# Modulation rows added after the transposition, constants and low-rank weights loaded in parts, two low-rank projections in step, two extra matmuls

## What was changed

- The constants are loaded in two parts: the identity and the small columns (134 words a partition) on ScalarE's queue, the rest ahead of the level masks on SyncE's. Three users of the rest wait for it.
- The two full modulation tables of the first part are no longer loaded; only their eight used rows each are, on ScalarE's queue. TensorE transposes them early; they are added and multiplied on 128 x 32 words after the transposition of the sums. The matmul with the identity goes.
- The low-rank weights are loaded in two halves; the first two projections go chunk by chunk together, the third comes after.
- Two matmuls of 128 x 512 whose result nobody reads stand before and after the transposition of the sums.
- ScalarE applies a Tanh to a word that nobody reads, ahead of the chunks.

```diff
@@ -53,10 +53,9 @@
 C_KK, C_KA, C_RK, C_GNG, C_GNB = (TAPS + 7 + n for n in range(5))
 C_N = TAPS + 12
 
-K_ID, K_HEAD, K_ONES, K_UPPER, K_MASK, K_IOTA = 0, 128, 256, 384, 512, 1024
-K_EPS = K_IOTA + S
-K_ONE = K_EPS + 3
-K_E2 = K_ONE + 3
+K_ID, K_EPS, K_ONE = 0, 128, 131
+K_HEAD, K_ONES, K_UPPER, K_MASK, K_IOTA = 134, 262, 390, 518, 1030
+K_E2 = K_IOTA + S
 K_N = K_E2 + E + 2
 BIG = 3.0e38
 
@@ -153,7 +152,8 @@
         xn = view(r_a, "p (g d) -> p g d", g=G)
         modT = view(r_kb[:, 0:32], "p (m r) -> p m r", m=4)
         mod0 = r_E[:, 0:512]
-        madd0, mmul0 = r_ra[:, 0:512], r_ra[:, 512:1024]
+        first = view(r_ra[0:4 * G, 0:1024], "p (n c) -> p n c", n=2)
+        first_T = view(r_ra[:, 1024:1088], "p (n m j r) -> p n m j r", n=2, m=4, j=4)
         madd, mmul = (view(r_hT[:, 1024 * n:1024 * (n + 1)], "p (b n) -> p b n", b=2) for n in range(2))
         mod = view(r_mod, "p (b n) -> p b n", b=2)
         hT = view(r_hT, "p (c t) -> p c t", c=KC)
...
@@ -335,15 +335,12 @@
 
         @block.sync
         def _(sp):
-            sp.dma_start(const, const_in).then_inc(s["in_const"], 16)
-            sp.dma_start(condT, cond_in).then_inc(s["in_cond"], 16)
             sp.dma_start(x0, x_in.rearrange("(g p) d -> p g d", p=P)).then_inc(s["in_x"], 16)
             for k in range(KC):
-                if k == 4:
-                    sp.dma_start(madd0, mod_in[0, :, 0:512]).then_inc(s["in_mod"], 16)
-                    sp.dma_start(mmul0, mod_in[1, :, 0:512]).then_inc(s["in_mod"], 16)
                 sp.dma_start(ada0[:, k, :], ada_w[k * P:(k + 1) * P, 0:2048]).then_inc(in_ada0[k], 16)
-            sp.dma_start(lora1, lora1_in).then_inc(s["in_lora"], 16)
+            for hf in range(2):
+                sp.dma_start(lora1[:, 4 * hf:4 * hf + 4, :], lora1_in[:, 4 * hf:4 * hf + 4, :])\
+                    .then_inc(s["in_lora_b" if hf else "in_lora"], 16)
             sp.dma_start(chan, chan_in).then_inc(s["in_chan"], 16)
             for d in range(2):
 
@@ -353,6 +350,7 @@
                 sp.dma_start(w2p[64 * d:64 * d + 64, d, :], w2_in[d]).then_inc(s["in_lora2"], 16)
                 sp.dma_start(a2p[64 * d:64 * d + 64, d, :], a2_in[d]).then_inc(s["in_lora2"], 16)
             sp.dma_start(g2, g2_in).then_inc(s["in_lora2"], 16)
+            sp.dma_start(const[:, K_HEAD:], const_in[:, K_HEAD:]).then_inc(s["in_rw"], 16)
             sp.dma_start(level_f, level_in).then_inc(s["in_rw"], 16)
             for n, (kind, col) in enumerate(win_cols.items()):
                 if n == 2:
@@ -518,6 +516,12 @@
                     last = pe.transpose(ps[1 + 2 * g + c // 4][:, (c % 4) * T:(c % 4 + 1) * T],
                                         xn[:, g, c * P:(c + 1) * P], ident)
                 last.then_inc(s["xT_tr"], 1)
+            pe.wait_ge(s["in_mod"], 64)
+            for n in range(2):
+                for m in range(4):
+                    last = pe.matmul(ps[5][:, n * 32 + m * 8:n * 32 + m * 8 + 8], first[:, n, m * P:(m + 1) * P],
+                                     ident[0:4 * G, 0:4 * G], start=True, stop=True)
+            last.then_inc(s["first_tr"], 1)
             pe.wait_ge(s["silu"], 1)
             for k in range(KC):
                 pe.wait_ge(in_ada0[k], 16)
@@ -525,19 +529,34 @@
                     last = pe.matmul(ps[0][32 * j:32 * j + 32, :], siluT[:, k, :], ada0[:, k, j * 512:(j + 1) * 512],
                                      start=(k == 0), stop=(k == KC - 1), skip_group_check=True)
                 last.then_inc(s["ada0_acc"], 1)
-                if k == 5:
-                    pe.wait_ge(s["madd_one"], 1)
-                    pe.matmul(ps[0], ident, madd0, start=False, stop=False, skip_group_check=True)
+
+            def keep_clock(count):
+
+                for _ in range(count):
+                    pe.matmul(ps[7], ident, xn[:, 0, 0:512], start=True, stop=True)
+
+            keep_clock(1)
             pe.wait_ge(s["mod0"], 1)
             for m in range(4):
-                last = pe.matmul(ps[5][:, m * 8:(m + 1) * 8], mod0[:, m * P:(m + 1) * P], used_rows, start=True, stop=True)
+                last = pe.matmul(ps[0][:, m * 8:(m + 1) * 8], mod0[:, m * P:(m + 1) * P], used_rows, start=True, stop=True)
             last.then_inc(s["mod0_tr"], 1)
+            keep_clock(1)
+            for k in range(KC):
+                pe.wait_ge(s["in_lora"] if k < 4 else s["in_lora_b"], 16)
+                pe.wait_ge(s["hT_a"], k + 1)
+                pe.wait_ge(s["hT_v"], k + 1)
+                for n in range(2):
+                    last = pe.matmul(bank_of(n)[:, 0:N], lora1[:, k, n * P:(n + 1) * P], hT[:, k, :],
+                                     start=(k == 0), stop=(k == KC - 1))
+                    if k == KC - 1:
+                        last.then_inc(s["l2_mm"], 1)
 
             for n, (kind, q, d, _e) in enumerate(items):
                 out = bank_of(n)
-                if n == 0:
-                    pe.wait_ge(s["in_lora"], 16)
-                    pe.wait_ge(s["modT"], 1)
+                if n < 2:
+                    continue
+                if n == Q:
+                    pe.wait_ge(s["in_rw"], 32)
                 if n >= 8:
 
                     if items[n - 8][3] == "a":
@@ -546,9 +565,6 @@
                         pe.wait_ge(s["kk"], emptied(n - 7, "v"))
                 if kind == "l1":
                     for k in range(KC):
-                        if n == 0:
-                            pe.wait_ge(s["hT_a"], k + 1)
-                            pe.wait_ge(s["hT_v"], k + 1)
                         last = pe.matmul(out[:, 0:N], lora1[:, k, q * P:(q + 1) * P], hT[:, k, :],
                                          start=(k == 0), stop=(k == KC - 1))
                 elif kind in "wa":
@@ -860,6 +876,11 @@
         @block.scalar
         def _(a):
             a_at = Steps()
+            a.dma_start(condT, cond_in).then_inc(s["in_cond"], 16)
+            a.dma_start(const[:, 0:K_HEAD], const_in[:, 0:K_HEAD]).then_inc(s["in_const"], 16)
+            for j in range(4):
+                a.dma_start(first[G * j:G * j + G], mod_in[:, 32 * j:32 * j + G, 0:512].rearrange("n r c -> r n c"))\
+                    .then_inc(s["in_mod"], 16)
             a.wait_ge(s["in_cond"], 16)
             a.activation(condS, condT, ACT.Sigmoid).then_inc(s["silu_sig"], 1)
             a.wait_ge(s["in_x"], 16)
@@ -868,6 +889,7 @@
                 a.wait_ge(s["a_step"], a_at.after("ms_x", g + 1))
             a.wait_ge(s["in_const"], 16)
             a.activation(rsx[:, 0:G], ssx[:, 0:G], ACT.Sqrt, scale=1.0 / D, bias=eps[0]).then_inc(s["rs_x"], 1)
+            a.activation(ssx[:, 2:3], ssx[:, 0:1], ACT.Tanh)
             a.wait_ge(s["xT_tr"], KC)
             a.wait_ge(s["modT"], 1)
             for c in range(KC):
...
@@ -1200,12 +1222,21 @@
             v.wait_ge(s["rs_x"], 2)
             for g in range(G):
                 v.tensor_scalar(xn[:, g, :], x0[:, g, :], rsx[:, g:g + 1], None, ALU.mult).then_inc(s["xn"], 1)
-            v.wait_ge(s["in_mod"], 32)
-            v.tensor_scalar(madd0, madd0, const[:, K_ONE:K_ONE + 1], None, ALU.add).then_inc(s["madd_one"], 1)
+            v.wait_ge(s["first_tr"], 1)
+            early = ps[5][:, 0:64].rearrange("p (n m j r) -> p n m j r", n=2, m=4, j=4)
+            v.tensor_copy(first_T[:, 0, :, 0:2, :], early[:, 0, :, 0:2, :])
+            v.tensor_copy(first_T[:, 1], early[:, 1])
+            v.tensor_scalar(first_T[:, 0, :, 2:4, :], early[:, 0, :, 2:4, :], 1.0, None, ALU.add)\
+                .then_inc(s["v_step"], v_at.mark("first_one"))
             v.wait_ge(s["ada0_acc"], KC)
-            v.tensor_tensor(mod0, ps[0], mmul0, ALU.mult).then_inc(s["mod0"], 1)
+            v.tensor_copy(mod0, ps[0]).then_inc(s["mod0"], 1)
             v.wait_ge(s["mod0_tr"], 1)
-            v.tensor_copy(modT.rearrange("p m r -> p (m r)"), ps[5][:, 0:32]).then_inc(s["modT"], 1)
+            v.wait_ge(s["v_step"], v_at.after("first_one", 1))
+            v.tensor_tensor(modT.rearrange("p m r -> p (m r)"), ps[0][:, 0:32],
+                            first_T[:, 0].rearrange("p m j r -> p (m j r)"), ALU.add).then_inc(s["v_step"], v_at.mark("modT"))
+            v.wait_ge(s["v_step"], v_at.after("modT", 1))
+            v.tensor_tensor(modT.rearrange("p m r -> p (m r)"), modT.rearrange("p m r -> p (m r)"),
+                            first_T[:, 1].rearrange("p m j r -> p (m j r)"), ALU.mult).then_inc(s["modT"], 1)
             v.wait_ge(s["modT"], 1)
             v.wait_ge(s["xT_tr"], KC)
             for c in range(KC):
@@ -1215,6 +1246,7 @@
                                 ALU.mult, ALU.add).then_inc(s["hT_v"], 1)
 
 
+            v.wait_ge(s["in_rw"], 32)
             for q in range(Q):
                 for d in range(2):
                     n = 2 * q + d
...
```

(10 more changed lines are left out.)

## The computation

```python
mod_lat = (jax.nn.silu(c) @ ada_w[l] + ada_b[l]).reshape(c.shape[0], N_MOD, D_MODEL)
...
sh1, sc1, gt1, sh2, sc2, gt2 = [mod[:, i][:, None, :] for i in range(N_MOD)]
h = rms_norm(x, p['pre_mix_g']) * (1.0 + sc1) + sh1
proj = h @ p['w_in']
...
w_raw = p['rw_w0'][d] + jnp.tanh(h @ p['rw_w1'][d]) @ p['rw_w2'][d]
...
a = jax.nn.sigmoid((p['rw_a0'][d] + (h @ p['rw_a1'][d]) @ p['rw_a2'][d]).astype(f32)).reshape(shp)
...
g = jax.nn.sigmoid(h @ p['rw_g1']) @ p['rw_g2']
```

## Baseline

| what | us |
|---|---|
| median of 3 runs | 1334.73 (1334.07 to 1335.14) |
| the profiled execution | 1337.95 |
| its span | 1336.1 |
| TensorE busy (matmul) | 1208.0 |
| VectorE busy | 449.9 |
| ScalarE busy | 202.4 |
| GpSimd busy | 135.0 |

### Its profile

The page is one execution under the profiler, slowest core; times in us unless marked ns, Lnnn a source line. Parts: engine busy times, 40 slices in busy tenths (PEclk is TensorE's granted clock), DMA queues, the critical chain, the costliest instruction groups (busy, mean ns, idle before and its releaser), DMA issues.

```text
span 1336.1 us, 15693 instructions
## 1 busy us (share of the span) xinstructions
PE 1208.0 (90%) x6062; PEld 581.3 (44%) x6062; DVE 449.9 (34%) x942; ACT 202.4 (15%) x400; POOL 135.0 (10%) x187
## 2 busy tenths in 40 slices
PE   4899998988979999999989898998989899898987
PEld 1786876776453333333323232332323233332323
DVE  0498888866232122121321212132121212212123
ACT  1411231323220110101111110111101010110102
POOL 1103656743000000000000000000000000000000
PEclk9899999999969999999999999999999999999999
DMA  9900363122939999999999999999999999999991
GB/s 360 351 26 28 143 254 127 33 95 65 374 129 389 428 429 429 427 430 426 430 428 428 429 427 430 428 429 429 427 430 427 429 429 428 429 428 429 428 428 51
DMA packets 41935, 452.99 MB, mean 339 GB/s; under 512 B 5280, under 2 KB 5424, under 8 KB 14128
## 3 DMA queue, kind: packets, MB, share of 16 engines
q1 hardware_dynamic: 41424, 451.77, 81.0%
q0 software_dynamic: 480, 0.80, 0.2%
HBM read 451.25 MB, written 1.31 MB: 339 GB/s over the span
## 4 chain that ended last, share of the span: by engine, by line
PE 45%; DMA 38%; DVE 10%; issue 3%; POOL 1%; ACT 1%; SPq 1%; DVEq 0%; ACTq 0%; POOLq 0%
DMA ring<-in_w_gu 36%; PE bank L477 19%; PE bank L508 8%; PE bank L571 4%; PE bank L626 2%; DMA front<-in_lora 2%; PE bank L761 2%; PE bank L444 2%; DVE front L1260 1%; DVE ring L1392 1%; DVE front L1160 1%; PE bank L552 1%; PE bank L673 1%; PE bank L470 1%; DVE ring L1400 1%
## 5 line engine op out<-in xcount | busy, mean ns | idle before, releaser
L477 PE MATMUL bank<-ring,front 128*64 128x512 f32 x2048 | 453.1, 595 | 23.3 <-DMA ring<-in_w_gu 23.0
L477 PEld LDWEIGHTS bank<-ring,front 128*64 128x64 f32 x2048 | 141.6, 137 | 332.6 <-issue 278.9
L1167 DVE TENSOR_SCALAR front<-bank 128x512 f32<-128x512 f32 x32 | 22.1, 691 | 488.7 <-PE bank L477 488.7
L508 PE MATMUL bank<-ring,front 128*64 128x512 f32 x512 | 125.0, 645 | 5.3 <-ACT front L855 5.3
L508 PE MATMUL bank<-front 128*64 128x512 f32 x512 | 113.4, 595 | 8.4 <-ACT front L855 8.4
L848 ACT ACTIVATE front<-front 128x512 f32<-128x512 f32 x32 | 20.1, 630 | 490.9 <-DVE front L1167 490.9
L1189 DVE COPY front<-bank 64x512 f32<-64x512 f32 x32 | 21.9, 683 | 207.1 <-PE bank L508 207.1
L508 PEld LDWEIGHTS bank<-ring,front 128*64 128x64 f32 x512 | 39.3, 147 | 80.8 <-issue 80.8
L508 PEld LDWEIGHTS bank<-front 128*64 128x64 f32 x512 | 35.3, 137 | 76.2 <-issue 64.0
L444 PE MATMUL bank<-front 128*128 128x128 f32 x544 | 66.1, 282 | 1.4 <-DVE front L1148 1.4
L444 PEld LDWEIGHTS bank<-front 128*128 128x128 f32 x544 | 64.6, 198 | 1.5 <-DVE front L1148 1.5
(11 more groups left out here) (244 smaller groups left out, 1139.7 us busy)
## 6 DMA issues: line engine op xcount, KB each, us to landing
ring<-in_w_gu SPq DMA_DIRECT2D x128, 2048.0 KB, 23.4
ring<-in_w_down SPq DMA_DIRECT2D x32, 2048.0 KB, 20.0
front<-in_w_down SPq DMA_DIRECT2D x32, 2048.0 KB, 21.8
ring<-in_ada_w SPq DMA_DIRECT2D x24, 1024.0 KB, 12.6
ring<-in_w_in SPq DMA_DIRECT2D x5, 2048.0 KB, 23.4
ring<-in_w_out SPq DMA_DIRECT2D x1, 4096.0 KB, 13.5
front<-in_x SPq DMA_DIRECT2D x2, 1024.0 KB, 6.7
front<-in_lora SPq DMA_DIRECT2D x1, 1536.0 KB, 27.6
```

The lines of the kernel that those rows point to most:

```text
L477: last = pe.matmul(ps[r][64 * hf:64 * hf + 64, :], xT[:, k, S * q:S * q + S], wgu[:, k, r * F + hf * 512:r * F + hf * 512 + 512], start=Fa ...
L508: last = pe.matmul(ps[2][64 * c:64 * c + 64, :], actT[:, m, 64 * hf:64 * hf + 64], wdn[q][hf][:, m, c * 512:(c + 1) * 512], start=(k == 0) ...
L1167: v.tensor_scalar(glu, ps[0], 7.0, None, ALU.min).then_inc(s["glu_ready"], 1)
```

## Timing with the edit

Change in run time: -0.41%.

Over 20 runs of each, the median went from 1336.03 us to 1330.01 us. The ratio is 0.9959, with a 95% interval from 0.9951 to 0.9966: 5.5 us of the 1334.73 us of before, between 4.5 and 6.5; the two medians are 6.0 us apart. The profiled execution of the changed kernel took 1327.23 us, the shortest of its 20 (up to 1334.38), and the one of before 1337.95 us, near the long end of its 20 (1333.76 to 1338.11). So the two traces show a larger difference, 10.8 us of span, than the medians do.

What follows compares the result with a forecast made beforehand. Where the change acts, the prediction took weight arrival and then TensorE to bound the kernel. Its terms, 2.4 + 1.6 + 3.3 = 7.3 us (4.0 without full clock), became a likeliest 6.5 us: 1328.2 us, between 1325.5 and 1331.3.

Steps and rivals of the forecast that it cites:

- What is won in the head reaches the end: Behind the wide projections the chain is engine work, not transfers, until the experts; a microsecond won reaches the end nearly whole.
- Fewer bytes: Queue ahead of the modulation weights: 1.0 MB of constants and modulation tables less, at 420 GB/s worth 2.4 us.
- The wait for the low-rank weights: Gap from last modulation matmuls to low-rank matmuls: loading halves ends the wait for the whole table, 1.6 us won.
- some 0.5 us: In that gap: cost of the busy-keeping matmul and the two short vector operations together.
- The clock: The 48 low-rank matmuls: 10.4 us instead of 13.69 at full clock, 3.3 us won; full clock given 6 in 10.
- to later transfers: Behind the head: in the likeliest case later transfers take a little of the 7.3 us, leaving 6.5 us.
- sum of 7.3 us: Whole gain with the full clock: 2.4 + 1.6 + 3.3 us; without it 4.0 us.
- the strongest way to a slower end: Fifth low-rank item's wait for constants and level masks ends some 10 us behind the third projection: about 1337.5 us.
- the three terms: Gains forecast in the head: 2.4 us from fewer bytes, 1.6 from the gap, 3.3 from the clock.

## Looking back

### Why the prediction was right, and where its steps missed

**The main cause.** The kernel became 5.5 us faster because TensorE reaches the low-rank and wide projections earlier: the weights ahead of them land earlier, the low-rank weights are no longer waited for, and the low-rank matmuls run mostly at the full clock. In the first pair of traces the low-rank matmuls begin at 31.87 instead of 37.99 us and take 10.61 instead of 13.69 us, 9.19 us together. In a second pair of traces the wide projections begin at 53.79 against 58.39 us, only 4.60 us earlier. The mean of the two is 6.9 us, above the 5.5 us (4.5 to 6.5) of the timed runs; two pairs are few, and the changed kernel's were one of its fastest executions and one of its slow ones (1327.23 and 1333.66 us). In the timed runs two of the three parts show: without the two unread matmuls the ratio to before was 0.9987, and with the low-rank weights in one load and their projections one after another 0.9982, against 0.9959. The third, fewer bytes, shows in the head of the traces only. The forecast was 6.5 us, 1328.2 us.

**What is won in the head reaches the end.** A microsecond won in the head was to reach the end nearly whole, through engine work. This step held. From the beginning of the experts to the end all eight traces (two of each kernel, one each of three variants with a part of the change taken back and of one with more unread matmuls) take 949.0 to 949.8 us, and no transfer stands in the chain between the wide projections and the experts, before or after. The first pair's spans differ by 10.8 us: 9.19 of the head, 1.72 of the stretch from the wide projections to the experts, less 0.11 behind. The second pair's differ by 2.5 us: 4.60 of the head, less 2.02 of that stretch and 0.08 behind. It takes 325.4 to 329.5 us, though from the wide projections on the work is the same in all eight; its length goes with the granted clock, which averaged 0.98 from 160 to 320 us in the two shortest (325.44 and 325.95 us) and 0.95 in the longest (329.49 us). So it scatters the total by some 4 us. Whether the head has a part in that is not shown: the three traces whose head kept the full clock have 325.44 to 326.60 us there, the other five 326.45 to 329.49.

**Fewer bytes, 2.4 us forecast.** The constants and the two modulation tables, 1.0 MB (the constants are 128 x 1128 words and not 1124, the same 0.58 MB), were to leave the queue ahead of the modulation weights. With them put back the last block of these weights came at 30.36 instead of 27.82 us, 2.54 us later, so the term is right for the bytes. But against the kernel before the last block came 4.39 us earlier: the step left out 1.85 us. The run with the bytes put back shows when most of it is won. Its last block still comes 1.85 us earlier (30.36 against 32.21) with the same bytes ahead of it, and from 3 to 8 us it moved 395 GB/s where that kernel moved 273: (395 - 273) x 5 us = 0.61 MB, or 1.5 us at 420 GB/s. The earlier issue of x is at most 0.45 us of it (1.21 instead of 1.66 us in that run). In front of these weights it differs from the kernel before in that the condition and the first 134 columns of the constants go by ScalarE's queue, with the used rows of the tables besides; what of this raised the rate was not tried. In the changed kernel the 67 KB of constants on ScalarE's queue landed in 5.2 us while the modulation blocks were in flight; before, the two tables that stood behind four blocks on SyncE's queue took 15.9 us. The Trainium skill, "DMA: Bandwidth & Descriptors", section "Queues, rings and completion order", says that each DMA engine takes turns between the queues it has work for; these two landings agree with it.

**The wait for the low-rank weights, 1.6 us forecast.** Right in size where the clock held: the gap from the last block to the low-rank matmuls shrank from 5.78 to 4.05 us, and with one whole load and the projections in sequence they began at 33.53 instead of 31.87 us, 1.66 later. Wrong in one item: the added unread matmuls were to cost part of some 0.5 us. At the full clock they cost nothing, since without them the gap was 4.05 us too. In the second pair of traces nothing of this term was left: the gap was 7.35 us against 6.06 before, as the matmuls in it ran at half the clock.

**The clock, 3.3 us forecast with 6 chances in 10.** The two unread matmuls were to keep the full clock for the low-rank matmuls. The size was right in the first trace (13.69 - 10.61 = 3.08 us), and the two matmuls do matter: without them the granted clock was 0.66 from 33 to 38 us, the 48 low-rank matmuls took 12.30 us, and the timed ratio went from 0.9959 back to 0.9987. The step that failed is that the clock is at risk only between the last block and the low-rank matmuls. In a second trace of the same kernel it fell earlier, where TensorE waits for blocks that come every 2.5 us: it was 0.86 from 20 to 28 us and 0.50 from 28 to 33. The gap was then 7.35 us instead of 4.05, and the two matmuls, at 1.9 to 2.0 us each, made it longer; the first still ran when the vector copy behind the last block was done. The trace of the kernel before had shown this fall already, and why it cost nothing there (start, duration, instruction, idle before and releaser):

```profile
27.23 1.93 PE L525 MATMUL bank<-ring,front 128*32 128x512 f32 x8 [1.42 <-DMA ring<-in_ada_w]
...
37.99 13.67 PE L552 MATMUL bank<-front 128*128 128x256 f32 x48 [2.84 <-DMA front<-in_lora]
```

The sixth block's matmuls took 1.93 us there, where the eighth's took 1.07 (the granted clock was 0.75 from 28 to 33 us), and TensorE still had 2.84 us to wait for the low-rank weights afterwards. The change took that wait away, and so a fall of the clock ahead of it came to stand in the chain. The Trainium skill, "TensorE: Matmul & The Clock Gate", section "HAM oscillation — how this bites in real kernels", describes matmul groups that wait for transfers and so fall back to half clock. The second trace of the changed kernel agrees with that, but not with the waits of some 3 to 5 us in the page's example: here the clock fell behind waits of 1.22 and 1.43 us, and the measurement decides.

**The fraction lost "to later transfers".** A little of the sum of 7.3 us was to go to later transfers. This step missed. No later transfer binds: the level masks, the last of the loads that the fifth low-rank item now waits for, were being converted at 40.31 us, before the next group of projections began at 43.03. So the strongest way to a slower end, that wait, did not come about. What the traces show between the 9.19 us of the first pair and the 5.5 of the timed runs is a clock that differs between executions, in the head (wide projections at 50.18 or 53.79 us) and in the middle, from there to the experts (325.95 or 328.47 us).

**What was luck.** That 6.5 us lies near the measured 5.5 is in part luck. In the second pair of traces the three terms were 4.39 us for the arrival, -1.29 for the gap and 1.49 for the clock, where 2.4, 1.6 and 3.3 were forecast: an arrival term that was too small made up for a clock that does not hold each time.

**What stays open.** The timed runs don't show the bytes: with them back in front the ratio is 0.9961, against 0.9959, although that head is 2.5 us longer than the better of the two traces of the change. It had the full clock from 0 to 215 us, and its wide projections began at 52.71 us, near the mean of those two, 52.0; that later arrivals spare the clock is a reading of one trace, not shown. Filling the waits between the blocks with three more unread matmuls gave the full clock and 50.08 us in its profile, and 0.9960 in the total; six runs can't tell whether it helps.

### What to carry to other kernels

Taking parts back one at a time shows what they are worth together: without the two unread matmuls, or with the low-rank load whole and its projections in sequence, about half of the gain or more was gone, as in either trace TensorE idled ahead of the low-rank matmuls and the granted clock was 0.66 from 33 to 38 us. The bytes, put back, took 2.5 us in the head and nothing measurable in the total. A filler matmul cost nothing here at the full clock (the gap was 4.05 us with and without the two) and stood in the chain at 1.9 to 2.0 us once the clock had fallen; look upstream, at the stretch where the matmuls are paced by arrivals, for the place where it falls. A wait that is taken away may have hidden such a fall. And one trace of each kernel can be from opposite ends of the spread: cut the span at milestones, and compare two traces of each, before a difference is put down to the change.

### What was not expected of the hardware

The same program drew its clock differently from one execution to the next. The last modulation block's eight matmuls took 1.06 us in one trace and 1.94 in another, though both times they began at 27.8 to 27.9 us; the waits ahead of them were no longer than 1.43 us. The Trainium skill, "TensorE: Matmul & The Clock Gate", section "What's actually happening", says of the slow matmuls at a kernel's start that their number differs between runs of the same kernel. Here the same is seen 25 us into the kernel, with TensorE already at the full clock before.

The timeline of the second trace of the changed kernel (start, duration, instruction, idle before and releaser):

```profile
22.95 1.06 PE L529 MATMUL bank<-ring,front 128*32 128x512 f32 x8 [1.22 <-DMA ring<-in_ada_w]
25.44 1.61 PE L529 MATMUL bank<-ring,front 128*32 128x512 f32 x8 [1.43 <-DMA ring<-in_ada_w]
27.91 1.94 PE L529 MATMUL bank<-ring,front 128*32 128x512 f32 x8 [0.86 <-DMA ring<-in_ada_w]
29.77 2.08 PE L536 MATMUL bank<-front 128*128 128x512 f32 x2
```

The clock falls during the second of these groups. In this stretch only waits of 1.22 and 1.43 us came before that; in the other trace of the same kernel 0.86, 1.42 and 1.42 us stood in the same places, and the clock held.
